# Hybrid decoder layer on eight cores: the third adaLN sum is moved ahead of column 2 on VectorE, the row constants to the end of the early loads, and two query tiles ahead of a weight split on ScalarE

## The chip, the cores and the metric

The kernel runs as one program on all eight cores of one Trainium2 chip, two dies of four cores. Each core computes one block of 128 tokens of the output and repeats for it what it needs of the tokens before. There is no exchange between cores. The time is the device time of the slowest core in microseconds, as a median over runs.

A core has TensorE (PE: matmuls; PEld are its weight loads), VectorE (DVE), ScalarE (ACT), GpSimd (POOL) and the queue of SyncE (SP), which here issues nearly all DMAs. Each engine takes its own instructions strictly in the order of the program and waits at semaphores, so an instruction that waits holds up everything behind it on that engine.

## The reference, cut to what matters

```python
mod = jax.nn.silu(c) @ w_ada[l] + b_ada[l]
shift, scale, gate = jnp.split(mod, 3, axis=-1)
h = rmsnorm(x, norm_w[l]) * (1.0 + scale[:, None, :]) + shift[:, None, :]
proj = h @ w_in[l]
aq, ak, av, az, mq, mk, mv, mo, mz, mi, mf, ga, gm = jnp.split(proj, split_idx, axis=-1)
...
y_att = (att * jax.nn.silu(az)) @ w_att_branch[l]
mq = jax.nn.silu(causal_conv(mq, conv_q[l]))
mk = jax.nn.silu(causal_conv(mk, conv_k[l])) * (M_HEAD_DIM ** -0.5)
hm = mlstm_chunkwise(mq, mk, mv, i_pre, logf)
...
merged = jax.nn.sigmoid(ga) * y_att + jax.nn.sigmoid(gm) * y_m
x = x + gate[:, None, :] * (merged @ w_out[l])
return rmsnorm(x, final_norm_w)
```

The sequence is 1024 tokens, the model 1024 wide, all in float32. What counts here is the beginning: the conditioning vector `c` gives a scale and a shift for each of the 1024 channels (adaLN), the normed `x` is scaled and shifted to `h`, and `h` is multiplied by the mLSTM key weights (`k0`, `k1`: 512 columns each) for all tokens and by the mLSTM query weights (`mq0`, `mq1`) for the core's own 128.

## The kernel before

**Splitting.** A float32 product is made of three passes on float32r parts: high by high, low by high, high by low (lines 464 to 466, `passes`). ScalarE makes the high part of a weight unit (`split_high`, line 374, `w_hi<-raw`), VectorE subtracts it to get the low part (`split_low`, line 380). A weight chunk of 1024 by 512 comes in four units of 512 KB. A ring of eight slots holds them, four for each half; a chunk's units can be loaded when the chunk that used the same half before has been consumed.

**Early loads.** SP issues, in this order: the eight blocks of `x` (`x_in`, 512 KB each) with adaLN tile 0 among them, unit 0 of `k0`, then adaLN tiles 1 to 7 (`ada_tile`, 1 MB each, `load_ada`) with units 1, 2 and 3 of `k0` behind tiles 2, 4 and 6. Tiles 0 to 3 have slots of their own; tile `j` from 4 on waits until column `j - 4` is done (`mod_full`). Behind tile 2 and unit 1 stand six waits for all of `x` to have left PSUM (`bank_free`), and then two small loads, `rows_k` and `sel` (lines 425 and 426), whose place in SBUF is that of `x_in`. All later loads stand behind these.

**The adaLN columns.** Channel tile ("column") `j` of 128 channels needs a sum over the 1024 elements of `silu(c)` times tile `j`. For columns 0 to 2 TensorE makes it (`mod_sums`, line 496) and VectorE copies it (`move_rows`, line 1258). For columns 3 to 7 VectorE makes it by nine instructions (`ada_sum`, lines 1269, 1272 and 1276). Two buffers `acc` are used in turn. Then TensorE turns the sum into a column (`mod_columns`, line 508; it raises `mod_full`), and VectorE makes scale and shift from it (`mod_vectors`, lines 1290 to 1293).

**The k0 loop.** For each column `k` ScalarE applies scale and shift to both halves of 512 tokens (line 873) and takes the high part (line 876), VectorE takes the low part (`h_low`, line 1313), and TensorE runs nine matmuls a half into six PSUM banks (three key tiles). `MODS_AFTER` says behind which half-column TensorE makes which `mod_columns`. Before the loop TensorE runs `WARM_UP` matmuls of no use but to be busy (line 653). On VectorE the order per column from 3 on is `ada_sum(j)`, `h_low(j - 1)`, `mod_vectors(j)`, and for even `j` `split_low` of a unit of `k0`.

**After the loop.** TensorE makes the gate rows (line 686), key tile 3, and the query tiles (`query_tiles`, line 540): `mq0` as two tiles `mq00` and `mq01` at once, then `mq10` and `mq11` of `mq1` one after the other. `mq10` uses the PSUM banks of `mq00` and `mq11` those of `mq01`; ScalarE empties them (`query_in`, lines 900 and 902). Key tile 4, the first of `k1`, uses the banks of `mq10`. The loads of `k1` take the slots that `mq0` leaves. ScalarE's order is: two units of `k1` split, `query_in(0)`, `query_in(1)`, two units of `k1`, `key_out(2)` (line 892), `query_in(2)`, `query_in(3)`. VectorE makes the low parts of `k1` (all four) and then the row work that starts with the copy `m_row`, the convolution of the queries, and that of the keys (line 1355).

**GpSimd** sums the adaLN gate (`gate_sums`, lines 1208 to 1214) in four steps once the row work has given `m_bc` (line 976); each step frees a slot, and SP's loads of chunk `kv` wait for them (`gate_stepped`). Behind these stand the loads of `aq0` and all that follows.

## Time and profile before

| | us |
|---|---|
| median of 3 runs | 400.69 (400.08 to 415.64) |
| profiled execution, its own time | 401.31 |
| span of its slowest core, core 2 | 399.0 |
| spans of the eight cores | 388.3 to 399.0 |
| PE, DVE, ACT, POOL busy in the span | 352.2, 288.7, 247.8, 55.4 |
| moved by DMA | 75.70 MB, mean 190 GB/s |

The span runs from the first to the last instruction of a core; the execution's own time holds 2.3 us more. Busy times overlap, so their sum says nothing of the end. Times in the rows below are microseconds from the span's start, of core 2 where no other is named.

### The profile page before, as it was taken

Reading aid. Unit: us, or ns where it says so; the run is one execution under the profiler, and the core shown is the slowest. Engines: PE = TensorE matmul, PEld = TensorE weight load, DVE = VectorE, ACT = ScalarE, POOL = GpSimd, SP = SyncE. Lnnn points to the kernel's source line nnn. Section 1 sums busy time; section 2 is a strip of 40 time slices with the busy share of each in tenths; the row PEclk is TensorE's granted clock in tenths of the full one; section 3 lists DMA queues with packets and bytes.
Section 4 is the critical chain, followed back from the end, with each engine's and each line's share of the span. In section 5 each row is a group of like instructions: output and inputs, shape, how many; then the busy total and the mean of one; then the engine's idle time right before and its main releaser. Section 6 shows DMA issues by size and latency. Waiting matters only on the chain.

```text
span 399.0 us, 5024 instructions; the slowest of 8 cores (388.3 to 399.0 us)
## 1 busy us (share of the span) xinstructions
PE 352.2 (88%) x1832; PEld 290.8 (73%) x1832; DVE 288.7 (72%) x434; ACT 247.8 (62%) x363; POOL 55.4 (14%) x64
## 2 busy tenths in 40 slices
PE   0588798998599999999888969999999999979882
PEld 0566587777598888878666748888888888966672
DVE  0384989837469998699877996376586755959975
ACT  3485645444465646977547987595797645558631
POOL 3230000300000889910000000000000000010000
PEclk9899899999989999999989989999999999989998
DMA  7998942106829211177899985337548966899901
GB/s 189 315 331 260 320 170 91 53 0 162 260 69 283 71 55 53 53 168 245 225 295 254 311 294 159 101 111 209 162 145 253 296 206 206 259 313 329 253 7 53
DMA packets 27634, 75.70 MB, mean 190 GB/s; under 512 B 2901, under 2 KB 11093, under 8 KB 26074
## 3 DMA queue, kind: packets, MB, share of 16 engines
q1 hardware_dynamic: 27322, 74.85, 62.3%
q10 hardware_dynamic: 288, 0.52, 0.4%
q8 instruction: 15, 0.25, 0.3%
q14 instruction: 9, 0.07, 0.1%
HBM read 74.84 MB, written 0.52 MB: 189 GB/s over the span
## 4 chain that ended last, share of the span: by engine, by line
PE 59%; issue 11%; DMA 10%; DVE 10%; SPq 7%; ACT 2%; POOL 0%; DVEq 0%; POOLq 0%; ACTq 0%
PE pp L464 15%; PE pp L466 15%; PE pp L465 15%; DMA raw<-weights 7%; SPq L409 4%; DMA x_in<-x 4%; PE pp L540 3%; PE pp L571 3%; SPq L400 2%; DVE keys L1355 2%; PE pp L601 2%; DVE acc L1272 2%; DVE x_lo L1559 1%; DVE w_lo L380 1%; PE pp L686 1%
## 5 line engine op out<-in xcount | busy, mean ns | idle before, releaser
L380 DVE TENSOR_TENSOR w_lo<-raw,w_hi 128x1024 fp32r<-128x1024 f32 x88 | 103.0, 1219 | 16.0 <-ACT w_hi L374 15.2
L374 ACT ACTIVATE w_hi<-raw 128x1024 fp32r<-128x1024 f32 x88 | 88.8, 1052 | 33.5 <-DMA raw<-weights 32.1
L464 PE MATMUL pp<-ht_hi,w_hi 128*128 128x512 f32 x128 | 51.9, 406 | 1.3 <-DVE ht_lo L1313 1.2
L464 PE MATMUL pp<-w_hi,ho_hi 128*128 128x512 f32 x104 | 44.1, 424 | 8.3 <-DVE w_lo L380 8.0
L466 PE MATMUL pp<-ht_hi,w_lo 128*128 128x512 f32 x128 | 50.4, 394 | 0.0
L465 PE MATMUL pp<-ht_lo,w_hi 128*128 128x512 f32 x128 | 50.3, 393 | 0.0
L466 PE MATMUL pp<-w_hi,ho_lo 128*128 128x512 f32 x104 | 43.1, 414 | 0.0
L465 PE MATMUL pp<-w_lo,ho_hi 128*128 128x512 f32 x104 | 42.7, 411 | 0.0
L464 PEld LDWEIGHTS pp<-w_hi,ho_hi 128*128 128x128 f32 x104 | 20.7, 199 | 15.8 <-issue 10.2
L1355 DVE SCALAR_TENSOR_TENSOR keys<-pp,vec,keys 128x1021 f32<-128x1021 f32 (+2 forms) x24 | 30.8, 1282 | 0.9
L464 PEld LDWEIGHTS pp<-ht_hi,w_hi 128*128 128x128 f32 x128 | 24.5, 191 | 6.8 <-issue 1.7
L466 PEld LDWEIGHTS pp<-ht_hi,w_lo 128*128 128x128 f32 x128 | 24.3, 190 | 5.3
L465 PEld LDWEIGHTS pp<-ht_lo,w_hi 128*128 128x128 f32 x128 | 24.5, 191 | 4.7
L464 PE MATMUL pp<-at_hi,x_hi 128*128 128x512 f32 x64 | 25.5, 398 | 0.2 <-DVE x_lo L1559 0.2
L466 PE MATMUL pp<-at_hi,x_lo 128*128 128x512 f32 x64 | 24.9, 390 | 0.0
L465 PE MATMUL pp<-at_lo,x_hi 128*128 128x512 f32 x64 | 24.9, 390 | 0.0
L466 PEld LDWEIGHTS pp<-w_hi,ho_lo 128*128 128x128 f32 x104 | 20.5, 197 | 5.1
L465 PEld LDWEIGHTS pp<-w_lo,ho_hi 128*128 128x128 f32 x104 | 20.8, 200 | 4.6
L873 ACT ACTIVATE xt<-xt,shift,scale 128x512 f32<-128x512 f32 x16 | 12.9, 808 | 17.6 <-DVE scale L1293 17.5
L481 PE MATMUL pp<-vec,x_in 128*128 128x128 f32 x64 | 11.1, 344 | 14.1 <-DVE x_in L1280 14.0
L540 PE MATMUL pp<-h_own,raw 128*128 128x132 f32 x128 | 16.8, 296 | 5.4 <-ACTq L906 4.2
L481 PEld LDWEIGHTS pp<-vec,x_in 128*128 128x128 f32 x64 | 9.9, 183 | 15.1 <-issue 10.9
(260 smaller groups left out, 703.8 us busy)
## 6 DMA issues: line engine op xcount, KB each, us to landing
raw<-weights SPq DMA_DIRECT2D x96, 512.0 KB, 6.4
ada_tile<-ada SPq DMA_DIRECT2D x12, 1024.0 KB, 11.3
x_in<-x SPq DMA_DIRECT2D x8, 512.0 KB, 13.9
x<-x SPq DMA_DIRECT2D x8, 512.0 KB, 11.2
aside_raw<-weights SPq DMA_DIRECT2D x4, 512.0 KB, 8.5
fin_w<-final_w SPq DMA_DIRECT2D x1, 512.0 KB, 8.0
res<-x SPq DMA_DIRECT2D x1, 512.0 KB, 8.7
vec<-vec_pack ACTq DMA_DIRECT2D x1, 256.0 KB, 3.4
```

Source lines behind the costliest of these rows:

```text
L374: act.activation(w_hi[s][:, :, :], raw[s][:, :, :], ACT.Copy).then_inc(hi_made, 1)
L380: dve.tensor_tensor(w_lo[s][:, :, :], raw[s][:, :, :], w_hi[s][:, :, :].bitcast(F32), ALU.subtract).then_inc(lo_made, 1)
L400: sp.dma_start(raw[s][:, :, :], weights[UNIT_ROW[name] + q]).then_inc(slot_loaded[s], 16)
L409: sp.dma_start(x2[:, :, n, :], x_v[:, n, :].rearrange("p (d c) -> p d c", c=P)).then_inc(x_loaded[n], 16)
L464: pe.matmul(o, lh, rh, start=first, stop=False)
L465: pe.matmul(o, lh, rl, start=False, stop=False)
L466: return pe.matmul(o, ll, rh, start=False, stop=last)
L481: ins = pe.transpose(bank(BANKS[f"xt{n}"][half])[:, j * P:(j + 1) * P], x_in[:, n, (4 * half + j) * P:(4 * half + j + 1) * P], ident)
L540: ins = pe.matmul(bank(BANKS[name][tile])[:, 0:LEAD + P], raw[s][:, k % 2, w], h_own[:, k, :], start=(k == 0), stop=(k == KT - 1))
L571: ins = pe.matmul(bank(BANKS[name][n // 4])[:, (n % 4) * P:(n % 4 + 1) * P], keys[:, h % 2, f, n * P:(n + 1) * P], query[:, 2 * h + f, :], ...
L873: act.activation(h, h, ACT.Identity, scale=scale[:, k:k + 1], bias=shift[:, k:k + 1]).then_inc(h_made, 1)
L1355: dve.scalar_tensor_tensor(out=k[:, late:], in0=wide(f"key{c}")[:, 0:S - late], scalar=col(V_CK, 4 * c + j), in1=k[:, late:], op0=ALU.mult ...
```

## The change

Four edits. SP issues the small loads `rows_k` and `sel` after adaLN tile 7, with their six waits, so that tile 3 follows unit 1 of `k0` at once. VectorE makes the sum of column 3 before it copies the rows of column 2 (`SUMS` keeps the counts), takes `h_low(0)` ahead of `mod_vectors(1)`, and in the loop takes `split_low` ahead of `mod_vectors(j)`. TensorE runs 8 warm-up matmuls in place of 12, with `mod_columns(1)` after the second, and `mod_columns(4)` half a column later. ScalarE takes `query_in(0)` and `query_in(1)` ahead of all four splits of `k1`.

```diff
-MODS_AFTER = {(1, 0): 3, (2, 0): 4, (3, 1): 5, (4, 1): 6, (5, 1): 7}
+MODS_AFTER = {(1, 0): 3, (2, 1): 4, (3, 1): 5, (4, 1): 6, (5, 1): 7}
 TILED_MODS = 3
-WARM_UP = 12
+WARM_UP = 8
...
+SUMS = (0, 1, 3, 2, 4, 5, 6, 7)
+def rows_before(j):
+    return sum(1 if n < TILED_MODS else ADA_STEPS for n in SUMS[:SUMS.index(j)])
 def rows_made(j):
-    return j + 1 if j < TILED_MODS else TILED_MODS + ADA_STEPS * (j + 1 - TILED_MODS)
+    return rows_before(j) + (1 if j < TILED_MODS else ADA_STEPS)
...
                 if j % 2 == 0:
                     load("k0", j // 2, j // 2 + 1)
-                if j == 2:
-                    for b in range(6):
-                        sp.wait_ge(bank_free[b], ...)
-                    sp.dma_start(rows_k[:, :], row_pack).then_inc(rows_loaded, 16)
-                    sp.dma_start(sel[:, :], selectors).then_inc(rows_loaded, 16)
+            for b in range(6):
+                sp.wait_ge(bank_free[b], ...)
+            sp.dma_start(rows_k[:, :], row_pack).then_inc(rows_loaded, 16)
+            sp.dma_start(sel[:, :], selectors).then_inc(rows_loaded, 16)
...
-            for _ in range(WARM_UP):
+            for n in range(WARM_UP):
+                if n == 2:
+                    mod_columns(1)
                 pe.matmul(bank(MOD_BANKS[0])[:, 0:P], ident, ident, start=True, stop=True)
-            mod_columns(1)
...
-            split_high(act, "k1", range(2))
             query_in(0)
             query_in(1)
-            split_high(act, "k1", range(2, UNITS))
+            split_high(act, "k1")
...
             split_low(dve, "k0", (0,))
+            h_low(0)
             mod_vectors(1)
-            h_low(0)
+            ada_sum(3)
             move_rows(2)
             h_low(1)
             mod_vectors(2)
             split_low(dve, "k0", (1,))
-            for j in range(TILED_MODS, KT):
+            h_low(2)
+            mod_vectors(3)
+            for j in range(4, KT):
                 ada_sum(j)
                 h_low(j - 1)
-                mod_vectors(j)
                 if j % 2 == 0:
                     split_low(dve, "k0", (j // 2,))
+                mod_vectors(j)
```

On SP, before, from unit 1 of `k0` (`raw_114`) on; `ada_tile_144` to `147` are the four slots of adaLN tiles, `147` that of tile 3:

```order
L400 DMA raw_114<-weights 128x1024
L425 DMA rows_k<-row_pack 32x36
L426 DMA sel<-selectors 4x512
L406 DMA ada_tile_147<-ada 128x2048
L406 DMA ada_tile_144<-ada 128x2048
L400 DMA raw_115<-weights 128x1024
```

The same place on SP now:

```order
L408 DMA raw_114<-weights 128x1024
L414 DMA ada_tile_147<-ada 128x2048
L414 DMA ada_tile_144<-ada 128x2048
L408 DMA raw_115<-weights 128x1024
L414 DMA ada_tile_145<-ada 128x2048
```

Tile 3 now stands directly behind unit 1; the two small loads have moved behind tile 7.

On VectorE, before, from the low part of unit 0 of `k0` (`w_lo_121`) to the first instruction of the sum of column 3 (it reads `ada_tile_147`); `ht_lo` is `h_low`, `mod_t`, `shift` and `scale` are `mod_vectors`, and the copy into `acc_150` is `move_rows(2)`:

```order
L380 TENSOR_TENSOR w_lo_121<-raw_113,w_hi_129 128x1024
L1290 TENSOR_TENSOR mod_t<-pp,vec 128x1
L1291 TENSOR_TENSOR shift<-pp,vec 128x1
L1293 SCALAR_TENSOR_TENSOR scale<-mod_t,vec 128x1
L1313 TENSOR_TENSOR ht_lo<-xt,ht_hi 128x512 x2
L1258 COPY acc_150<-pp 128x256
L1313 TENSOR_TENSOR ht_lo<-xt,ht_hi 128x512 x2
L1290 TENSOR_TENSOR mod_t<-pp,vec 128x1
L1291 TENSOR_TENSOR shift<-pp,vec 128x1
L1293 SCALAR_TENSOR_TENSOR scale<-mod_t,vec 128x1
L380 TENSOR_TENSOR w_lo_122<-raw_114,w_hi_130 128x1024
L1269 TENSOR_SCALAR acc_152<-ada_tile_147,silu_c 128x256
```

The same place on VectorE now:

```order
L388 TENSOR_TENSOR w_lo_121<-raw_113,w_hi_129 128x1024
L1318 TENSOR_TENSOR ht_lo<-xt,ht_hi 128x512 x2
L1295 TENSOR_TENSOR mod_t<-pp,vec 128x1
L1296 TENSOR_TENSOR shift<-pp,vec 128x1
L1298 SCALAR_TENSOR_TENSOR scale<-mod_t,vec 128x1
L1274 TENSOR_SCALAR acc_152<-ada_tile_147,silu_c 128x256
L1274 TENSOR_SCALAR acc_153<-ada_tile_147,silu_c 128x256
L1277 SCALAR_TENSOR_TENSOR acc_152<-ada_tile_147,silu_c,acc_152 128x256
...
L1281 TENSOR_TENSOR acc_152<-acc_152,acc_153 128x256
L1263 COPY acc_150<-pp 128x256
L1318 TENSOR_TENSOR ht_lo<-xt,ht_hi 128x512 x2
```

The whole sum of column 3 has moved ahead of the copy `acc_150`, which column 2 waits for.

On ScalarE, before, from the last row function (`row_e`) to the table load of `key_out(2)`; `w_hi_133` to `136` are the four units of `k1`, `xq` and `query` are `query_in`:

```order
L955 ACTIVATE row_e<-row_e 32x128
L374 ACTIVATE w_hi_133<-raw_117 128x1024
L374 ACTIVATE w_hi_134<-raw_118 128x1024
L900 ACTIVATE xq<-pp 128x262
L902 ACTIVATE query<-pp,vec 128x128 x2
L900 ACTIVATE xq<-pp 128x262
L902 ACTIVATE query<-pp,vec 128x128 x2
L374 ACTIVATE w_hi_135<-raw_119 128x1024
L374 ACTIVATE w_hi_136<-raw_120 128x1024
L892 ACT_TABLE_LOAD
```

The same place on ScalarE now:

```order
L961 ACTIVATE row_e<-row_e 32x128
L906 ACTIVATE xq<-pp 128x262
L908 ACTIVATE query<-pp,vec 128x128 x2
L906 ACTIVATE xq<-pp 128x262
L908 ACTIVATE query<-pp,vec 128x128 x2
L382 ACTIVATE w_hi_133<-raw_117 128x1024
L382 ACTIVATE w_hi_134<-raw_118 128x1024
L382 ACTIVATE w_hi_135<-raw_119 128x1024
L382 ACTIVATE w_hi_136<-raw_120 128x1024
L898 ACT_TABLE_LOAD
```

The first two query tiles leave PSUM ahead of the splits of units 0 and 1, not behind them.

## Rows read from the trace of the kernel before

**Rows 1.** Timeline of VectorE: start, time, engine, line, tiles [idle before, releaser].

```profile
36.69 0.42 DVE L1258 COPY acc<-pp 128x256 f32<-128x256 f32 x1 [2.93 <-PE pp L496]
...
40.75 0.61 DVE L1269 TENSOR_SCALAR acc<-ada_tile,silu_c 128x256 f32<-128x256 f32 x2
...
44.11 1.28 DVE L1313 TENSOR_TENSOR ht_lo<-xt,ht_hi 128x512 fp32r<-128x512 f32 x2
45.31 0.15 DVE L1290 TENSOR_TENSOR mod_t<-pp,vec 128x1 f32<-128x1 f32 x1
...
64.00 0.61 DVE L1269 TENSOR_SCALAR acc<-ada_tile,silu_c 128x256 f32<-128x256 f32 x2
```

**Rows 2.** Timeline of ScalarE, column 2: first scaling and second high part.

```profile
39.73 0.82 ACT L873 ACTIVATE xt<-xt,shift,scale 128x512 f32<-128x512 f32 x1 [3.34 <-DVE scale L1293]
...
41.94 0.63 ACT L876 ACTIVATE ht_hi<-xt 128x512 fp32r<-128x512 f32 x1
```

**Rows 3.** Timeline of TensorE, before and in the k0 loop.

```profile
33.30 0.47 PE L464 MATMUL pp<-ht_hi,w_hi 128*128 128x512 f32 x1 [1.20 <-DVE ht_lo L1313]
...
44.24 0.79 PE L508 MATMUL pp<-ones,acc 128*128 128x1 f32 x4 [2.85 <-DVE acc L1276]
...
67.49 0.61 PE L508 MATMUL pp<-ones,acc 128*128 128x1 f32 x4 [1.00 <-DVE acc L1276]
```

**Rows 4.** Timeline of SP on core 2: the issue of tiles 3 and 4.

```profile
29.70 0.83 SPq L406 DMA_DIRECT2D ada_tile<-ada  x2
```

**Rows 5.** DMA issues of core 2, 29.69 to 30.08 us (tile 3): KB, us to landing.

```profile
ada_tile<-ada SPq DMA_DIRECT2D x1, 1024.0 KB, 8.5
```

**Rows 6.** Timeline of SP on core 6: the same issue.

```profile
29.13 0.83 SPq L406 DMA_DIRECT2D ada_tile<-ada  x2
```

**Rows 7.** DMA issues of core 6, 29.1 to 29.48 us (tile 3).

```profile
ada_tile<-ada SPq DMA_DIRECT2D x1, 1024.0 KB, 5.9
```

**Rows 8.** Windows of core 2: length, busy of each engine, clock, DMA share, GB/s.

```profile
30.00:32.00 2.00, 2.00 (x20) 2.00 (x19) 0.51 (x1) 1.57 (x3) 0.00 (x0) 1.00 0.51 187
40.00:48.00 8.00, 5.15 (x19) 3.92 (x18) 7.93 (x22) 4.69 (x8) 0.00 (x0) 0.79 0.99 311
```

**Rows 9.** The same of core 6, 30 to 32 us.

```profile
30.00:32.00 2.00, 1.68 (x16) 1.59 (x15) 0.33 (x4) 1.00 (x2) 0.00 (x0) 1.00 0.97 327
```

**Rows 10.** The same of core 0, 40 to 48 us.

```profile
40.00:48.00 8.00, 5.15 (x24) 4.01 (x25) 7.87 (x23) 4.25 (x7) 0.00 (x0) 1.00 0.98 282
```

**Rows 11.** Timeline of TensorE at the query tiles of mq0 and of mq10.

```profile
97.43 7.44 PE L540 MATMUL pp<-h_own,raw 128*128 128x132 f32 x64 [1.16 <-DVEq L1359]
...
109.22 5.51 PE L540 MATMUL pp<-h_own,raw 128*128 128x132 f32 x32 [4.20 <-ACTq L906]
```

**Rows 12.** Timeline of ScalarE at the same place.

```profile
103.60 1.06 ACT L374 ACTIVATE w_hi<-raw 128x1024 fp32r<-128x1024 f32 x1 [3.15 <-DMA raw<-weights]
...
108.12 0.37 ACT L900 ACTIVATE xq<-pp 128x262 f32<-128x262 f32 x1
...
110.29 2.00 ACT L374 ACTIVATE w_hi<-raw 128x1024 fp32r<-128x1024 f32 x2 [0.19 <-ACT query L902]
112.31 1.28 ACT L892 ACT_TABLE_LOAD   x1
...
114.83 0.39 ACT L900 ACTIVATE xq<-pp 128x262 f32<-128x262 f32 x1 [0.17 <-PE pp L540]
```

**Rows 13.** DMA issues, 104.8 to 105.5 us: unit 3 of k1, issued at 104.90.

```profile
raw<-weights SPq DMA_DIRECT2D x1, 512.0 KB, 5.3
```

**Rows 14.** Timeline of VectorE: first instruction behind the low parts of k1.

```profile
114.91 0.21 DVE L1423 COPY m_row<-pp 1x64 f32<-1x64 f32 x1 [1.17 <-PE pp L714]
```

**Rows 15.** Timeline of GpSimd: what precedes the first gate sum.

```profile
129.16 0.47 POOL L1200 TENSOR_TENSOR dec<-m_bc,vec 128x128 f32<-128x128 f32 x1 [53.00 <-ACT m_bc L976]
```

**Rows 16.** Waits of SP, 110 to 180 us: in total, times, longest.

```profile
SPq L400 <- POOL gate_acc L1214: 50.9, 4, 19.7
```

**Rows 17.** The page's slices of the span: DMA busy share in tenths, 40 slices.

```profile
DMA  7998942106829211177899985337548966899901
```

More of the change, by code:

```diff
@@ L420, in _ @@
                     load("k0", j // 2, j // 2 + 1)
-                if j == 2:
-                    for b in range(6):
-                        sp.wait_ge(bank_free[b], max(BANK_USE[f"xt{n}", b] for n in range(NB) if b in BANKS[f"xt{n}"]) + 1)
-                    sp.dma_start(rows_k[:, :], row_pack).then_inc(rows_loaded, 16)
-                    sp.dma_start(sel[:, :], selectors).then_inc(rows_loaded, 16)
+            for b in range(6):
+                sp.wait_ge(bank_free[b], max(BANK_USE[f"xt{n}", b] for n in range(NB) if b in BANKS[f"xt{n}"]) + 1)
+            sp.dma_start(rows_k[:, :], row_pack).then_inc(rows_loaded, 16)
+            sp.dma_start(sel[:, :], selectors).then_inc(rows_loaded, 16)
             sp.dma_start(w_gf[:, :, :], w_gates).then_inc(small_loaded, 16)
@@ L1270, in ada_sum @@
                     else:
-                        dve.wait_ge(acc_made, rows_made(j - 1) + k - 1)
+                        dve.wait_ge(acc_made, rows_before(j) + k - 1)
                         ins = dve.scalar_tensor_tensor(out=a, in0=ada_tile[s][:, k, :], scalar=silu_c[:, k:k + 1], in1=a,
@@ L1274, in ada_sum @@
                     ins.then_inc(acc_made, 1)
-                dve.wait_ge(acc_made, rows_made(j - 1) + KT)
+                dve.wait_ge(acc_made, rows_before(j) + KT)
                 dve.tensor_tensor(acc[j % 2][0][:, :], acc[j % 2][0][:, :], acc[j % 2][1][:, :], ALU.add).then_inc(acc_made, 1)
```

## Prediction

> **What bounds the kernel now.** I read the busy times first: TensorE is busy in 88% of the span, so what can be won is its idle time and the work behind it. The timeline of TensorE then shows where it waits. In the k0 loop it waits twice for sums that VectorE makes, 2.85 us at 44.24 (sum of column 3) and 1.00 us at 67.49 (sum of column 7) [rows 3]. At the query tiles it waits 4.20 us at 109.22 for ScalarE to empty the banks of the first two [rows 11], and the 32 matmuls behind that wait take 5.51 us where 64 of the same took 7.44, so 3.72 would do: 1.8 us more went to a lower clock. VectorE in turn stands idle for 2.93 us before the copy of column 2 [rows 1], while 3.36 us of summing for column 3 (40.75 to 44.11) still lie ahead of it. These three places are what the change touches.
>
> **The k0 loop.** VectorE is through with what now stands ahead of the sum of column 3 by 33.8 at the latest (36.69 less 2.93 [rows 1]), so the sum begins when tile 3 has landed. It lands at 38.2 now, issued at 29.70 and 8.5 us under way [rows 4, 5], after a stretch in which the DMA engines of core 2 were half idle (share 0.51 [rows 8]). On core 6 the same issue came at 29.13, the engines stayed full (0.97 [rows 9]), and it landed 5.9 us later, at 35.0 [rows 6, 7]. With the row constants gone from ahead of it, tile 3 is issued long before 28 us and queues behind the other early loads, so the engines don't run dry: I take core 6's 35.0. No wait at all (33.8) and today's 38.2 are the bounds.
>
> The first idle stretch is therefore filled only in part. From 35.0 the chain on VectorE is: sum 3.36, copy 0.34, low parts of column 1 1.20 (44.11 to 45.31 [rows 1]), vectors of column 2 0.34, so 40.25. ScalarE needs 2.84 us for a column (39.73 to 41.94 + 0.63 [rows 2]), 43.1, and the second low part follows: the vectors of column 3 start at 43.8, now 45.31. From here each column costs VectorE 3.36 + 1.20 + 0.34 = 4.9, columns 4 and 6 also 1.2 for a split (L380 in the profile's list of groups): 43.8 + 0.34 + 6.1 + 4.9 + 6.1 = 61.2 for the start of the sum of column 7, now 64.00 [rows 1]. That is **2.8 us**; 1.3 of it comes because VectorE waits less for TensorE's columns than on its way from 45.31 to 64.00 now. TensorE's last wait for VectorE [rows 3] ends as much earlier, and the loop behind it is TensorE's own work.
>
> What could take of this: TensorE starts the loop some 1.8 us earlier (31.5, not 33.30 [rows 3]), because the low part of column 0 no longer waits for column 1's vectors. Its two half-columns and the eight small matmuls between need about 5.3 of the 8.1 us that it is busy from 33.30 on, so it is done at 36.8 and waits for the copy until 38.8: the earlier start gains nothing and leaves a wait of 2.0 us. After the wait of 2.85 us core 2's clock was 0.79 on the mean of 40 to 48 us, part of the time at the lower of its two levels (1.2 and 2.4 GHz) [rows 8]; on core 0 TensorE was busy for the same 5.15 us and the clock stayed at 1.00 [rows 10]. A fall would cost TensorE the 1.8 us of rows 11, VectorE then waits for column 4 (asked at 49.9, there at 50.6), and 2.0 us are left of the 2.8. Both happen, so I take **2.4**; with the bounds of the landing the term lies between -1.2 (38.2 and a fall) and 4.0 (33.8).
>
> Costed at nothing: the four warm-up matmuls dropped (TensorE waits behind them anyway); the split ahead of the vectors for columns 4 and 6, which delays ScalarE by 1.2 but is covered by the next sum (3.36 against ScalarE's 2.84; without that cover up to 1.2 each); the two small loads, read only after the loop, whose two issues now stand ahead of the five small ones and of mq0's loads, which wait for column 4 anyway.
>
> Here a rule of the Trainium skill speaks against counting on order: "DMA: Bandwidth & Descriptors", section "Queues, rings and completion order", says that completion is not first-in first-out per issuing engine. If tile 3 passed others and came by 33.8, this term would be 4.0 instead of 2.8, if x was passed over, less; no row here shows such a landing.
>
> **The query tiles.** In today's times, without the first gain: mq0 ends at 97.43 + 7.44 = 104.87 [rows 11]. ScalarE has been free since 100.45 (103.60 less 3.15 [rows 12]), so the first tile's exit starts at 104.9 and not at 108.12; TensorE went on 1.10 us after that start (109.22), now at 106.0. The wait shrinks from 4.2 to 1.1 us, near the 1.16 after which the 64 matmuls ran at full speed, so mq10 takes 3.72: done at 109.7, mq11 at 113.5. Today, by the same count, 118.5.
>
> Two new waits cap that. First, key tile 4 needs the banks of mq10, and ScalarE empties them only after all four splits and the table load. Unit 3 of k1 lands at 104.90 + 5.3 = 110.2 [rows 13]; its split ends at 111.3 (now 112.29 [rows 12]); table load and key activation take 2.35 (112.31 to 114.83 less 0.17), the tile's exit 1.1: TensorE can go on at 114.8. So its gain is **3.7**, with a wait of 1.2 us in place of the old one. ScalarE's table load stands in that path with 1.28 us [rows 12]. "ScalarE: Activation LUTs", section "What ACT_TABLE_LOAD costs", of the Trainium skill puts a switch at about 2.66 us with its drain; by that figure the gain would be an estimated 2.3, but the row stands, since the next instruction could follow at once.
>
> Second, VectorE: the low parts of k1 end 1.0 us earlier, and the row work behind them, which waited 1.17 us for TensorE at 114.91 [rows 14], no longer waits: **2.2**. The convolved queries, the row maxima `m_bc` and with them GpSimd's start at 129.16 [rows 15] hang on VectorE. GpSimd's four gate sums are what SP waits for, 50.9 us in total [rows 16], before the last of kv and everything behind it can be loaded. So from about 170 us on the loads come 2.2 earlier, not 3.7. From there the DMA engines are busy for 70 us with digits 7, 7, 8, 9, 9, 9, 8 in slices of 10 us [rows 17]; the first two leave some room for loads that TensorE itself frees earlier. I take **2.5**, nearest to VectorE's end; the bounds are 1.0 (the split alone) and 3.7.
>
> **The sum.** 2.4 + 2.5 = 4.9. The profiled execution took 401.31, which becomes 396.4. It stood 0.62 above the median of the runs; from 400.69 I predict **395.8 us**.
>
> **Rivals.** (a) Both ends are reached: tile 3 is there in time and the loads follow TensorE. 4.0 + 3.7 = 7.7, 393.0 us. For it: TensorE's busy share of 88%, so that what frees it counts most. Against: both caps above are rows. (b) The query-tile gain is given back: if the loads between 170 and 240 us go at the rate of eight cores reading at once, an earlier start lands no earlier. Only 2.4 is left, 398.3. For it: the full slices; against: the two slices at 7, and that every core's demand moves with its own gain. (c) The change doesn't do what it says: tile 3 lands no sooner than now, at 38.2, the sum fills none of the idle time but stands ahead of column 2. -1.2 + 2.5, 399.4 us. For it: nearly all early loads are ahead in the queue; against: core 6. (d) Slower: one mechanism, the sum of column 3 as a plug on VectorE. Copy, low parts and vectors of column 2 queue behind it, and TensorE behind these, so every microsecond of tile 3's landing past 35.0 is paid in full. It decides from a landing at 39.9, where the 4.9 are used up; at 42 the time is 402.9. For it: tile 3 is now issued while x is still landing, with all eight cores loading; against: core 2 with its pause still had it at 38.2.
>
> **How the numbers follow.** Forecast 0.55, (a) 0.16, (b) 0.16, (c) 0.09, (d) 0.04. The range is from 392.0 (a, with 1 us for the run to run spread) to 400.0 (c), which leaves out (d) and the tails. A measurement of this kernel can tell about 2%, 8 us, from no change. Faster than 392.7 needs (a) and a little more: 0.10. Slower than 408.7 needs far more than (d) gives: 0.02. Within 2%: 0.88.
>
> **What would show it.** Tile 3's sum starts near 35 us and the vectors of column 3 near 44; TensorE's wait of 2.85 at 44.24 is gone and one of about 2 stands at 36.8 before column 2; the wait that now ends at 67.49 ends near 65. The query tile mq10 starts within 1.2 us after mq0 and takes 3.7; a new wait of about 1 us stands before key tile 4; GpSimd's first masking comes 4 to 5 us earlier, at 124 to 125. The prediction is wrong if tile 3's landing is far from 35, if mq10 still runs at the lower clock, or if the stretch from 170 to 240 us takes longer than now.

## The result and the profile after

| | before | changed |
|---|---|---|
| median of the runs side by side | 406.16 us (4 runs) | 401.78 us (4 runs) |
| undisturbed runs | 400.08, 400.69 | 393.96, 395.32 |
| ratio of these, 95% interval | | 0.9855 (0.9813 to 0.9897) |
| profiled execution, span of its slowest core (core 2) | 401.31, 399.0 | 395.32, 392.9 |
| spans of the eight cores in it | 388.3 to 399.0 | 384.6 to 392.9 |

In part of the runs of every kernel some cores of one die or both showed a lower granted clock and longer spans, which lifts both medians and puts 401.78 above the range of the prediction; everything below leaves these runs and cores out and calls the others undisturbed. So taken the change is worth 5.8 us (1.45% of 400.4), and 394.6 stands where 395.8 was forecast.

**The k0 loop, VectorE.** Timeline of VectorE, core 2 of the changed kernel (start, duration, engine, line, operation, count, in brackets the idle time before and what ended it; lines of the changed kernel are 4 to 8 higher than before):

```profile
34.94 0.62 DVE L1274 TENSOR_SCALAR acc<-ada_tile,silu_c 128x256 f32<-128x256 f32 x2 [3.03 <-DMA ada_tile<-ada]
38.31 0.42 DVE L1263 COPY acc<-pp 128x256 f32<-128x256 f32 x1
43.78 0.15 DVE L1295 TENSOR_TENSOR mod_t<-pp,vec 128x1 f32<-128x1 f32 x1
50.36 0.16 DVE L1295 TENSOR_TENSOR mod_t<-pp,vec 128x1 f32<-128x1 f32 x1 [0.46 <-PE pp L514]
61.65 0.62 DVE L1274 TENSOR_SCALAR acc<-ada_tile,silu_c 128x256 f32<-128x256 f32 x2
110.02 0.21 DVE L1431 COPY m_row<-pp 1x64 f32<-1x64 f32 x1
```

The sum of column 3 now begins at 34.94, but it waits 3.03 us for tile 3: VectorE was free at 31.9. The copy of column 2, now behind it, comes 1.6 us later than in [rows 1]; the rest of those rows comes earlier: the sum of column 3 5.8 us, its vectors 1.5, the sum of column 7 2.35. The last row has no wait before it, where [rows 14] had 1.17.

**TensorE**, timeline of the same core, with the first gate matmul at 74.37:

```profile
38.78 0.61 PE L514 MATMUL pp<-pick,acc 128*128 128x1 f32 x4 [2.14 <-DVE acc L1263]
65.16 0.61 PE L514 MATMUL pp<-ones,acc 128*128 128x1 f32 x4 [0.98 <-DVE acc L1281]
74.37 0.44 PE L692 MATMUL pp<-ht_hi,w_g 128*100 128x512 f32 x1
95.10 7.44 PE L546 MATMUL pp<-h_own,raw 128*128 128x132 f32 x64 [1.16 <-DVEq L1367]
103.32 3.84 PE L546 MATMUL pp<-h_own,raw 128*128 128x132 f32 x32 [0.63 <-ACTq L912]
107.23 3.87 PE L546 MATMUL pp<-h_own,raw 128*128 128x132 f32 x32
112.09 0.47 PE L470 MATMUL pp<-ht_hi,w_hi 128*128 128x512 f32 x1 [0.88 <-ACTq L912]
```

The wait of 2.85 us at 44.24 is gone and one of 2.14 stands before column 2. The gates come 2.33 us earlier (76.70 before). Between `mq0` and `mq10` 0.63 us are waited where it was 4.20 [rows 11], the 32 matmuls take 3.84 and not 5.51, and a new wait of 0.88 stands before key tile 4.

**ScalarE and GpSimd**, timelines of the same core:

```profile
102.19 0.39 ACT L906 ACTIVATE xq<-pp 128x262 f32<-128x262 f32 x1 [4.07 <-PE pp L546]
104.38 3.02 ACT L382 ACTIVATE w_hi<-raw 128x1024 fp32r<-128x1024 f32 x3 [0.19 <-ACT query L908]
107.66 1.06 ACT L382 ACTIVATE w_hi<-raw 128x1024 fp32r<-128x1024 f32 x1 [0.26 <-DMA raw<-weights]
108.73 1.28 ACT L898 ACT_TABLE_LOAD   x1
110.03 1.06 ACT L898 ACTIVATE keys<-keys 128x1024 f32<-128x1024 f32 x1
178.83 1.04 ACT L898 ACTIVATE keys<-keys 128x1024 f32<-128x1024 f32 x1
```

```profile
124.27 0.46 POOL L1205 TENSOR_TENSOR dec<-m_bc,vec 128x128 f32<-128x128 f32 x1 [50.44 <-ACT m_bc L981]
```

The exit of the first tile starts with the end of its matmuls, three splits run back to back (their units had landed), and the table load stands before the key activation, as forecast. GpSimd's start came from 129.16 [rows 15] to 124.27.

**Where the gain stands**, worked out from the timelines of TensorE in both profiles (differences of starts in us, mean of the eight cores):

| stretch | before | changed | difference |
|---|---|---|---|
| start to the gate matmuls | 76.46 | 74.47 | -2.0 (core 2: -2.3) |
| gates to `mq0` | 20.73 | 20.74 | 0 |
| `mq0` to key_query(0) | 34.31 | 29.44 | -4.9 (core 2: -4.4) |
| key_query(0) to key_query(3) | 55.02 | 55.88 | +0.9 |
| key_query(3) to the end | 210.24 | 208.85 | -1.4 |

key_query(0) to (3) are the query-by-key products of the four heads. The last row lies between 207.4 and 210.3 in all profiles of this study, highest in the kernel before, and is not counted as a gain of the change. The same matmul comes 6.0 us earlier on the mean at key_query(3), 6.3 at 240 us, still 6.4 at 346, and 7.4 at the end. On core 2 the stretch as a whole is no shorter (212.7 and 212.9): 1.0 us is lost by 240 us, and 0.9 won at a wait of TensorE at 352 us (2.27 before, with the clock falling after it at 355.1; 1.34 at 347 now, no fall), which no part of the change touches. The profile of before is also a long one: its eight spans have a mean of 396.8, where all runs have 395.0.

### The profile page after: what moved, and what is told of

Its sections match the earlier page's. It is cut to its first block, busy times and chain, and to the rows that moved or that the text cites. A ratio compares the mean times of both kernels' runs of the same rounds, so it can differ in the third digit from the quotient of the medians.

```text
span 392.9 us, 5008 instructions; the slowest of 8 cores (384.6 to 392.9 us)
## 1 busy us (share of the span) xinstructions
PE 350.2 (89%) x1824; PEld 287.1 (73%) x1824; DVE 289.2 (74%) x434; ACT 247.5 (63%) x363; POOL 55.4 (14%) x64
## 4 chain that ended last, share of the span: by engine, by line
PE 46%; DVE 20%; issue 11%; DMA 11%; SPq 8%; ACT 2%; POOL 0%; DVEq 0%; POOLq 0%; ACTq 0%
PE pp L470 13%; PE pp L471 12%; PE pp L472 12%; DMA ada_tile<-ada 6%; DMA raw<-weights 5%; SPq L417 4%; DVE keys L1363 4%; DVE acc L1277 2%; DVE w_lo L388 2%; SPq L408 2%; PE pp L607 2%; DVE query L1381 2%; PE pp L546 2%; DVE x_lo L1567 1%; SPq L421 1%
## 5 line engine op out<-in xcount | busy, mean ns | idle before, releaser
L470 PE MATMUL pp<-w_hi,ho_hi 128*128 128x512 f32 x104 | 43.3, 416 | 9.0 <-DVE w_lo L388 8.9
L472 PE MATMUL pp<-w_hi,ho_lo 128*128 128x512 f32 x104 | 42.1, 405 | 0.0
L487 PE MATMUL pp<-vec,x_in 128*128 128x128 f32 x64 | 11.7, 353 | 13.5 <-DVE x_in L1285 13.5
L879 ACT ACTIVATE xt<-xt,shift,scale 128x512 f32<-128x512 f32 x16 | 12.9, 809 | 16.0 <-DVE scale L1298 15.8
L1217 POOL TENSOR_TENSOR ada_tile<-ada_tile 128x1024 f32<-128x1024 f32 (+2 forms) x12 | 18.5, 1545 | 0.9
## 6 DMA issues: line engine op xcount, KB each, us to landing
ada_tile<-ada SPq DMA_DIRECT2D x12, 1024.0 KB, 11.6
```

Of the source, the lines that this page charges most:

```text
L470: pe.matmul(o, lh, rh, start=first, stop=False)
L472: return pe.matmul(o, ll, rh, start=False, stop=last)
L487: ins = pe.transpose(bank(BANKS[f"xt{n}"][half])[:, j * P:(j + 1) * P], x_in[:, n, (4 * half + j) * P:(4 * half + j + 1) * P], ident)
L879: act.activation(h, h, ACT.Identity, scale=scale[:, k:k + 1], bias=shift[:, k:k + 1]).then_inc(h_made, 1)
L1217: pool.tensor_tensor(tile[:, 0:n, :], tile[:, 0:n, :], tile[:, n:2 * n, :], ALU.add).then_inc(gate_stepped, 1)
```

## The experiments

Times are in us. "Span" is the mean over all cores on undisturbed dies in all runs of a kernel, with its standard error; the kernel before has 395.0 ± 0.3 (152 spans). The kernels ran in three groups of four, each group with its own runs of the kernel before (395.3, 394.8 and 394.9).

| kernel | spans | span | against before | undisturbed runs |
|---|---|---|---|---|
| changed (both times) | 44 | 389.3 ± 0.4 | -5.7 | 393.96, 395.32 |
| query tiles only | 20 | 390.8 ± 0.8 | -4.2 | 396.94 |
| loop only | 40 | 391.6 ± 0.5 | -3.4 | 396.57 to 398.24 (3) |
| row constants early | 52 | 390.3 ± 0.5 | -4.7 | 395.85 to 397.70 (5) |
| gate sum first | 16 | 397.1 ± 0.9 | +2.2 | none |
| tile 3 ahead of unit 1 | 16 | 387.6 ± 0.6 | -7.4 | 392.93 |
| gap filled | 12 | 389.8 ± 0.8 | -5.1 | 394.80 |
| exit first | 20 | 389.4 ± 0.7 | -5.6 | none |
| loads late | 32 | 389.2 ± 0.5 | -5.8 | 396.63 |
| tile 3 ahead of tile 2 | 24 | 386.7 ± 0.7 | -8.3 | 391.93, 392.31 |
| the same, and the key first | 16 | 386.1 ± 0.8 | -8.8 | none |
| vectors first | 24 | 390.1 ± 0.7 | -4.9 | 397.11 |

### The two parts, each alone

```diff
 (kernel before)
-            split_high(act, "k1", range(2))
             query_in(0)
             query_in(1)
-            split_high(act, "k1", range(2, UNITS))
+            split_high(act, "k1")
```

> The kernel before with only ScalarE's order at the query tiles changed. Theory: the two terms are independent, and the whole change's 5.8 us is 2.3 from the k0 loop and 3.5 from the query tiles. Then this kernel runs 3.5 us under the kernel before (ratio 0.991), the query tile mq10 starts within 1.1 us after mq0 and takes 3.9, and TensorE's wait of 2.85 at 44.24 stays as it was. Rival, the prediction's own size of this term: 2.5 us (0.994), because GpSimd's gate sums end only 2.2 earlier. Rival, the loads from 170 to 240 us give it back: ratio 0.999 or more, with longer waits of TensorE in that stretch.

Measured: 396.94 in its one undisturbed run, span -4.2. Rows of TensorE, core 4:

```profile
96.51 7.44 PE L540 MATMUL pp<-h_own,raw 128*128 128x132 f32 x64 [1.17 <-DVEq L1358]
104.73 3.84 PE L540 MATMUL pp<-h_own,raw 128*128 128x132 f32 x32 [0.63 <-ACTq L906]
```

The same picture as in the changed kernel. `mq0` to key_query(0) takes 29.2 on its four undisturbed cores in the profile: this part alone brings the whole 5 us there. At key_query(3) these cores are 4.4 us ahead of the mean of before, 4.1 without the 0.3 they already have at the gates. The first theory's size fits; the prediction's 2.5 is too small by 1.7 in the spans (two standard errors), and giving it all back is excluded.

```diff
 (changed kernel)
+            split_high(act, "k1", range(2))
             query_in(0)
             query_in(1)
-            split_high(act, "k1")
+            split_high(act, "k1", range(2, UNITS))
```

> The changed kernel with ScalarE's order at the query tiles put back to that of before, so that only the k0 loop's part is left. Theory: 2.3 us under the kernel before (ratio 0.994); TensorE's last wait for VectorE ends near 65.2, the query tiles wait 4.2 us as before. Rival, the gain comes from the clock alone (whether TensorE falls to its lower level near 40 us): then cores that fell show no gain at the gates and cores that did not fall show 2 us more. Rival, the two parts only pay together, because the loads behind both come at their own rate: ratio 0.998 or more.

Measured: ratio 0.9913 (0.9839 to 0.9987), span -3.4. The gates come at 74.9 on the mean, 1.5 earlier than before. That the clock makes the gain is refuted: the two cores whose clock did not fall near 40 us (0 and 3) reached the gates 38.7 and 38.9 after their sum of column 3 began, the others 39.2 to 40.8. Cores that fell are still 1.3 ahead at the gates of the six that fell in the kernel before, cores that did not fall 2.2 ahead of the two there. A fall takes some of the gain away; it does not make it. Both parts alone add up to 7.6, 1.9 more than together. 1.1 us of that has a place: with the loop part alone the second unit of `k1` lands 8.8 us after `mq0`'s start instead of 9.9 (mean of eight cores), and the wait before `mq10` shrinks from 4.4 to 3.3, which the other part removes anyway. The rest is within the standard errors, and its cause stays open.

### Tile 3's landing

```diff
 (changed kernel)
                     load("k0", j // 2, j // 2 + 1)
+                if j == 2:
+                    ... (the six waits, rows_k, sel)
-            ... (the same behind the loop over j)
```

> The changed kernel with the row constants and selectors loaded ahead of tile 3 again, all else as changed. Theory (the prediction's cap by tile 3's landing): tile 3 lands near 38.2, its sum stands ahead of column 2 on VectorE, vectors of column 3 come 3.3 us later (47.0), the first term turns from 2.3 into -1, and the kernel is 2.5 us under the kernel before (ratio 0.994), 3.3 slower than the changed one. Rival, the place of the loads does not matter, because VectorE's and TensorE's waits absorb it: as the changed kernel, ratio 0.986.

Measured: ratio 0.9893 (0.9837 to 0.9948), span 1.0 over the changed kernel, a third of what the theory said, since tile 3 lands late on five cores only. VectorE of core 0 and of core 4:

```profile
37.45 0.61 DVE L1275 TENSOR_SCALAR acc<-ada_tile,silu_c 128x256 f32<-128x256 f32 x2 [5.44 <-DMA ada_tile<-ada]
```

```profile
34.75 0.61 DVE L1275 TENSOR_SCALAR acc<-ada_tile,silu_c 128x256 f32<-128x256 f32 x2 [2.56 <-DMA ada_tile<-ada]
```

Core 0 reaches the gates at 77.19, core 4 at 74.16: 39.7 and 39.4 after these starts. The plug is shown core by core, and its price at the gates is one for one; what was mis-sized is how much the place of the row constants moves the landing (1.7 us on the mean, not 3.3). With this landing the new order on VectorE brings next to nothing: the gates come at 76.3 on the mean, 0.2 earlier than before. What the early landing would bring with VectorE's old order no run shows; there VectorE reached this sum only at 40.75, 2.5 us after tile 3's old landing.

```diff
 (changed kernel)
-                if j % 2 == 0:
+                if j % 2 == 0 and j > 2:
                     load("k0", j // 2, j // 2 + 1)
+                if j == 3:
+                    load("k0", 1, 2)
```

> The changed kernel with tile 3 loaded ahead of unit 1 of k0 (512 KB) and not behind it. In the changed kernel the gate matmuls start 39 us after the sum of column 3 on all eight cores, so each microsecond of tile 3's landing should count in full until VectorE is free (31.9 on core 2). Theory: tile 3 lands 1.5 to 2.5 us earlier (32.5 to 33.5), its sum starts there, TensorE's wait of 2.1 at 36.65 shrinks to under 1, the gates come 1.5 to 2 earlier than in the changed kernel, and the time is 392.9 (ratio to the kernel before 0.981). Rival, the first term is already at its end because a later wait of TensorE for column 7 sets the loop: ratio 0.986 as the changed kernel. Rival, unit 1 of k0 now comes too late for its split and gives the gain back.

Measured: the sum starts at 33.8 on the mean (35.0 in the changed kernel), the gates come at 72.9 (74.5), the span is 1.7 lower, one undisturbed run at 392.93. The theory holds; a later wait of TensorE did not take it.

```diff
-            for j in range(1, KT):
+            for j in (1, 3, 2):
                 load_ada(j)
+            load("k0", 1, 2)
+            for j in range(4, KT):
+                load_ada(j)
                 ...
```

> The changed kernel with tile 3 loaded ahead of tile 2 and of unit 1 of k0. With the 512 KB of unit 1 out of the way the sum of column 3 began 1.4 us earlier on the mean of the eight cores and the gates came 1.6 earlier. Theory (each microsecond of the landing counts until VectorE is free at 31.9): tile 3 lands near 31 us, its sum starts at 32.0 to 32.5, TensorE no longer waits before column 2, tile 2 comes at about 33.5 and costs TensorE at most 0.5, and the gates come 2.5 to 3 us earlier than in the changed kernel: 1 to 1.5 under the kernel with unit 1 moved, ratio to the kernel before 0.978. Rival, TensorE's own work is the loop's bound from here on: it starts at 31.0 and is busy for about 40.3 of the 43.5 us, so the gates come no earlier than 71.3. Rival, tile 2's later landing stops TensorE and its clock falls, and the gain is lost: ratio 0.982 or more.

Measured: 391.93 and 392.31, ratio 0.9783 (0.9723 to 0.9844). VectorE of core 2:

```profile
31.63 0.16 DVE L1301 SCALAR_TENSOR_TENSOR scale<-mod_t,vec 128x1 f32<-128x1 f32 x1
31.71 0.62 DVE L1277 TENSOR_SCALAR acc<-ada_tile,silu_c 128x256 f32<-128x256 f32 x2
```

TensorE of core 2:

```profile
33.07 1.07 PE L505 MATMUL pp<-ada_tile,c_wide 128*32 128x256 f32 x16
36.26 0.50 PE L517 MATMUL pp<-pick,acc 128*128 128x1 f32 x4
70.78 0.44 PE L695 MATMUL pp<-ht_hi,w_g 128*100 128x512 f32 x1
```

The sum follows column 1's vectors without a wait, on all eight cores; tile 2, now behind it, is in time for TensorE's sums at 33.07 (four other cores are idle for 0.3 to 0.5 us there); TensorE does not wait before column 2 at 36.26; no core's clock falls between 19 and 100 us. Means of the eight cores over the four kernels: sum starts at 36.7, 35.0, 33.8, 32.7, gates at 76.3, 74.5, 72.9, 71.9. About 1 us per us, until VectorE's own work ahead of the sum sets its start.

### The clock after the new wait

```diff
 (changed kernel)
                     if (k, half) == (0, 1):
+                        pe.wait_ge(mod_step, 5)
+                        for _ in range(16):
+                            pe.matmul(bank(MOD_BANKS[1])[:, 0:P], ident, ident, start=True, stop=True)
                         mod_columns(2)
```

> The changed kernel with 16 warm-up matmuls of 0.13 us between the first two half-columns of the k0 loop and column 2, where TensorE waits 2.1 us on core 2. Theory: what TensorE loses to the lower clock after that wait is small, since the cores that did not fall there reach the gates 38.9 us after the sum's start and those that fell 39.1 to 40.5; no core falls between 38 and 41 us, and the time is 0.3 to 1 us under the changed kernel (ratio to before 0.984). Rival, the prediction's price (0.8 on every core that falls), same size, so only the trace tells the two apart: which cores gain. Rival, the extra matmuls hold column 2 up and the time is the same or longer.

Measured: 394.80, span 389.8, no difference from the changed kernel. The 16 matmuls took 3.73 us, not 2.1 (TensorE of core 3; a call is two records, which the expectation's 0.13 overlooked), so column 2 came late:

```profile
36.55 3.73 PE L684 MATMUL pp<-vec 128*128 128x128 f32 x32
40.12 0.50 PE L515 MATMUL pp<-pick,acc 128*128 128x1 f32 x4
```

As a timing it therefore tells little, but it gives the price of a fall: without one the gates come 29.6 to 29.7 us after the sum of column 4 starts (cores 0 to 5 here; cores 5 and 7 of the changed kernel, which did not fall). The six cores of the changed kernel that fell needed 29.9 to 30.6, and the two that fell first (38.8 and 38.7, cores 4 and 6) lost 0.75 more before that sum. A fall costs 0.2 to 1.6 us, 0.8 on the mean of the six, where the prediction had 0.8.

### What is behind the query tiles

```diff
 (changed kernel)
-            key_out(2)
             query_in(2)
+            key_out(2)
```

> The changed kernel with the third query tile's exit ahead of the table load and the key activation on ScalarE. Theory: the new wait of up to 1.1 us before key tile 4 goes, key_query(0) starts up to 0.9 earlier, but VectorE's row work and GpSimd's gate sums start no earlier, so the loads of kv follow no earlier and TensorE gives most of it back in a wait for them: 0 to 0.4 us under the changed kernel (ratio 0.985). Rival, TensorE's gain goes through whole: 0.9 us (ratio 0.983). Rival, the key activation 1.1 us later holds up VectorE's convolution of the third key tile and key tile 6 behind it: ratio over 0.988.

Measured: span 389.4, no difference. On core 2 key tile 4 starts without a wait at 110.87, and key tile 6 gets one:

```profile
142.62 0.47 PE L470 MATMUL pp<-ht_hi,w_hi 128*128 128x512 f32 x1 [1.06 <-DVEq L1367]
```

It waits for banks that VectorE empties with the convolution of a key tile. key_query(0) comes 0.7 earlier (28.8 after `mq0`) and 0.8 is lost again by key_query(3): the third theory's mechanism at a smaller price. The new wait of 0.88 is thus worth nothing by itself.

```diff
 (changed kernel)
+                if name == "aq0":
+                    sp.dma_start(pad[:, :], inv_freq).then_inc(padded, 16)
+                    sp.wait_ge(padded, 16)
                 load(name)
```

> The changed kernel with one small load of its own (128 bytes) ahead of aq0's four loads, whose landing SP waits for, so that aq0 and what is behind it is issued 2 to 3 us later. The prediction's cap (the loads behind GpSimd's gate sums set the time from 170 us on) expects the full delay, 2 to 3 us over the changed kernel (ratio 0.992). Theory now: TensorE's waits from 180 to 240 us are for VectorE's low parts, which stand behind work on TensorE's own key_query results; aq0's last unit lands 2 to 3 us before it is wanted, so the delay costs under 1 us (ratio 0.986 to 0.988).

Measured: span 389.2, no difference. `aq0` is issued 2.7 to 4.1 us later after the last gate sum. On core 2 it lands no later for that (last unit 11.6 us after the gate sums, 11.8 in the changed kernel). On others it does, and TensorE waits. TensorE of core 6, loads late (the view of the first row ends at 184, after 15 of 32 matmuls), and then of core 6, changed kernel:

```profile
182.33 1.91 PE L582 MATMUL pp<-query,keys 128*128 128x128 f32 x15 [2.05 <-ACT keys L903]
192.11 0.47 PE L475 MATMUL pp<-w_hi,ho_hi 128*128 128x512 f32 x1 [0.36 <-DVE w_lo L389]
```

```profile
181.82 3.73 PE L577 MATMUL pp<-query,keys 128*128 128x128 f32 x32
194.13 0.47 PE L470 MATMUL pp<-w_hi,ho_hi 128*128 128x512 f32 x1 [2.97 <-DVE w_lo L388]
```

This is where the loads reach TensorE: ScalarE's last key activation stands behind the four splits of `aq0`, and key_query(3) needs it. But a wait of 2.05 there only takes the place of one that comes anyway, for VectorE's low parts of `aq1` (2.97 becomes 0.36): on this core some 2 us of lateness are taken back, which the prediction did not see. The test is weaker than planned, since of the later issue only 1.4 us is left at the landing (last unit, counted from GpSimd's first masking, mean of the six undisturbed cores) and 0.7 at key_query(3), which is made up by the matmul at 201 us.

```diff
 (kernel with tile 3 ahead of tile 2)
-            split_high(act, "aq0")
+            split_high(act, "aq0", range(2))
             key_out(7)
+            split_high(act, "aq0", range(2, UNITS))
```

> The same, and on ScalarE the last key activation ahead of the last two splits of aq0, behind which it stands in the changed kernel. There TensorE's key_query(3) starts within 0.2 us of that activation's end on five of eight cores and waits 0.1 to 0.5 us on three (0.6 and 1.2 in the kernel with the earlier tile): this is where the loads behind GpSimd's gate sums reach TensorE. Theory: these waits go, the activation ends 1 us or more ahead of key_query(3) on all cores, and the time is 0.3 to 1 us under the kernel without this edit. Rival, TensorE's next wait (VectorE's low parts of aq1, 2.1 us at 189.4) ends as before and takes it back: no difference. In both cases this is the fastest of all kernels, ratio 0.975 to 0.978.

Measured: span 386.1 ± 0.8 against 386.7 ± 0.7. On its two undisturbed cores in the profile the activation ends 1.9 and 2.7 us ahead of key_query(3), so the waits go; whether the time does cannot be told. That fits the loads' room but does not prove it.

```diff
 (changed kernel)
-            mask_own(0)
             gate_sums(0)
+            mask_own(0)
```

> The changed kernel with GpSimd's first gate sum ahead of its first masking, since its tile has landed at 113.8 while the masking waits until 124.3. Theory (GpSimd's stream is what lets only part of TensorE's gain through to the loads): the four sums end about 8 us earlier, the loads behind kv are issued 3 to 5 us earlier (the banks they go to are freed by TensorE then), and the kernel is 1 to 2 us faster than the changed one (ratio 0.982). Rival, the loads from 170 to 240 us are paced by the DMA engines or by TensorE's own slots: the sums end earlier and the time stays, ratio 0.986. Rival, slower: GpSimd at work from 114 to 123 us holds VectorE's row work up, and everything behind the row maxima comes later: ratio 0.990 or more.

Measured: span 397.1, 7.8 over the changed kernel. `mq0` to key_query(0) takes 37.9 and not 29.4. The first gate sum ends 8 to 12 us earlier, but the fourth 3 us later (at 168.7 to 169.6 us; 166.1 in the changed kernel). VectorE of core 3, then GpSimd:

```profile
112.67 1.91 DVE L1381 SCALAR_TENSOR_TENSOR query<-xq,vec,query 128x128 f32<-128x128 f32 x6
114.88 7.43 DVE L1381 SCALAR_TENSOR_TENSOR query<-xq,vec,query 128x128 f32<-128x128 f32 x6
122.30 1.47 DVE L1443 TENSOR_TENSOR_SCAN row_m<-row,row_g 4x128 f32<-4x128 f32 x1
```

```profile
116.14 3.60 POOL L1213 TENSOR_TENSOR ada_tile<-ada_tile,silu_c 128x2048 f32<-128x2048 f32 x1 [41.20 <-DMA ada_tile<-ada]
119.83 4.48 POOL L1217 TENSOR_TENSOR ada_tile<-ada_tile 128x1024 f32<-128x1024 f32 x3
```

Six instructions that took 1.91 us take 7.43 when GpSimd works beside them: one of them runs from 116.19 to 119.90, the length of GpSimd's first. The Trainium skill has this rule: "SBUF — State Buffer", section "SBUF: two separate sides", says that a VectorE instruction with two SBUF inputs and a GpSimd instruction that reads SBUF exclude each other for their whole length. The trace agrees with it (3.71 against 3.60 us). TensorE then waits 5.84 us for the row work. The slower rival was right by its mechanism; its "0.990 or more" put the floor of the price 6 us too low. So this run does not answer what it was made for; the run with the late loads does.

### The edit costed at nothing, and the changed kernel again

```diff
 (changed kernel)
                 h_low(j - 1)
+                mod_vectors(j)
                 if j % 2 == 0:
                     split_low(dve, "k0", (j // 2,))
-                mod_vectors(j)
```

> The changed kernel with VectorE's split of k0's units 2 and 3 behind the vectors of columns 4 and 6 again. The prediction costed this edit at nothing (the next sum covers ScalarE's delay): then the gates come as in the changed kernel, ratio 0.986. Rival, read from the changed trace: VectorE waits 0.46 us for column 4 behind the split at 50.36; without the split ahead it waits 1.6 and the split comes on top, so the sum of column 5 and the gates come 1 to 1.2 us later, ratio 0.989. Rival, the split ahead cost up to 1.2 us for column 6, where nothing was waited for: the gates come earlier, ratio 0.984.

Measured: the gates at 74.5 on the mean as in the changed kernel; span 390.1, 0.8 ± 0.8 over it. On the five cores whose clock did not fall near 40 us the sum of column 5 comes 6.1 after that of column 4, as on the two such cores of the changed kernel; on the other three the wait for column 4 (1.77 on core 6) and the split add up to 7.5 to 7.9, where the changed kernel's fallen cores have 6.4 to 7.0. Nothing, then, except where the clock fell, and there the edit saves about 1 us. The fewer warm-up matmuls and the two moved `mod_columns` have no run of their own.

> The changed kernel once more, as the measure for the other kernels of this row: ratio to the kernel before 0.985 (5.8 us), the gates on the mean of the eight cores at 74.5 us, key_query(0) at 124.6.

Measured: span 389.6 ± 0.7 (20 spans), key_query(0) at 124.7 and the gates at 74.3 on its six undisturbed cores: the first profile was no exception.

## Why the prediction was right, and where it was wrong

**Tile 3 and the first term: right, 0.4 too large on the mean.** Landing 35.0 forecast, 34.9 on core 2 and 35.0 on the mean. Vectors of column 3 43.8, measured 43.78. Sum of column 7 61.2, measured 61.65; the 0.46 us are the wait for column 4 that the fall of the clock brings, forecast as a possibility with 0.7. TensorE done with two half-columns at 36.8, waiting 2.0: measured 36.65 and 2.14. The term was 2.4; core 2 shows 2.3, the mean 2.0. The bound of 33.8 for no wait at all was too late: VectorE was free at 31.9, and with tile 3 ahead of tile 2 the gates come 4.6 us earlier than before, more than the 4.0 of that bound. Rival (c)'s price of -1.2 at a landing of 38.2 also holds: carried on from the kernel with the row constants early (36.7 and 76.3) at 1 us per us, the gates come at 77.8, 1.3 later than before. Rival (d)'s mechanism is the plug shown there; a landing at 39.9, from which it decides, was not reached (latest start 38.8, core 5 of that kernel).

**The query tiles at TensorE: right in kind, too small.** `mq10` started 0.8 us after `mq0` (forecast 1.1) and took 3.84 (3.72), the wait before key tile 4 was 0.88 (1.2). That makes 4.4 on core 2 and 4.9 on the mean, where 3.7 stood: on other cores the old wait had been as long as 5.2, and the 32 matmuls behind it had taken 5.9 on the mean, not 5.5.

**The cap behind them: this step failed.** The prediction let only 2.5 us of the query tiles' gain through, near VectorE's 2.2, because VectorE's row work and GpSimd's sums, and with them the loads from 170 us on, would gain only that. About 4.0 came through: key_query(3) starts 6.0 us earlier on the mean of the eight cores, of which 2.0 are the loop's. Less these 2.0, the path that the prediction named gains, on the mean: 3.0 at VectorE's `m_row` and at GpSimd's first masking (2.6 on core 2), 3.0 at the issue of `aq0`, 3.5 at the landing of its last unit, 3.6 at the end of ScalarE's last key activation and 4.0 at key_query(3). So VectorE's gain itself was put too low (0.4 of the missing 0.8 is `k1`'s last unit, which lands 12.5 us after `mq0`'s start instead of 12.9), the four loads were under way for less time (11.1 us from the first issue to the last landing, 11.7 before), and the last part is room: before the change the activation ended 1.2 us ahead of key_query(3) on the mean, now 0.8. That room was uneven, 2.7 us on core 5 and 0.14 on cores 1 and 2, so on the core that the prediction was read from there was next to none. ScalarE and TensorE of core 2, kernel before:

```profile
185.06 1.04 ACT L892 ACTIVATE keys<-keys 128x1024 f32<-128x1024 f32 x1
186.24 3.81 PE L571 MATMUL pp<-query,keys 128*128 128x128 f32 x32
```

Behind key_query(3) stands the wait of about 2 us for VectorE's low parts, which takes up what is waited for earlier, as the run with the late loads shows. So the cap cost TensorE's 4.9 only 0.9 us on the mean (key_query(0) to key_query(3)); by the prediction's argument it would have cost 2.4, since a larger gain at TensorE would have been worth nothing behind it. The query part alone shows 4.2 in the spans. The term is mis-sized by 1.5. With the first term at 2.0 instead of 2.4 that makes 6.0 at key_query(3) where 4.9 was forecast; the runs gave 5.8, the spans 5.7. That the sum is off by only 1.1 is in part luck: the first term came out 0.4 below the forecast, the second 1.5 above it.

Missed as well, though without effect on the sum, is that the loop part alone shortens the wait before `mq10` by 1.1, by an earlier landing of `k1`. The forecast should have asked for the room of those loads on every core, which the trace of before holds, and not only for their gain on one. The stretch from 170 to 240 us, on which rival (b) rested, did not get longer on the mean: from key_query(3) to the same matmul at 240 us it is 0.3 shorter. On core 2 it is 1.0 longer, so one core by itself would have spoken for (b).

**The table load: as its row.** It took 1.28 us again with the key activation 0.02 behind it. The gain of 2.3 worked out from "ScalarE: Activation LUTs", section "What ACT_TABLE_LOAD costs", in the Trainium skill would have been the worse estimate.

**The range.** 394.6 and the interval of the ratio (393 to 396 from 400.4) are in it. The median of all four runs, 401.78, is not.

## What to carry to other kernels

When an instruction is moved ahead on an engine that works in order, find the arrival it will wait for: here every microsecond of one load's landing was paid in full at the gates, and a few lines of load order (tile 3 ahead of tile 2: 392.1 us, ratio 0.9783) were worth another 2.5 us, more than any other edit tried on the changed kernel. Before a gain is capped by a slower stream beside it, measure that stream's room at the place where it is wanted, on every core. GpSimd's idle time is not free for work that runs beside VectorE's critical instructions.

## What was not expected of the hardware

**The clock.** Whether it fell after the wait before column 2 does not follow the length of that wait: TensorE of core 5 was idle for 2.53 us and kept its level, core 1 was idle for 1.55 and fell at 39.6. Windows of core 2 and core 5 of the changed kernel (us, busy time and count of each engine, granted clock, DMA share, GB/s):

```profile
40.00:48.00 8.00, 8.00 (x32) 6.50 (x31) 6.81 (x18) 6.50 (x9) 0.00 (x0) 0.81 0.95 290
```

```profile
40.00:48.00 8.00, 8.00 (x39) 6.67 (x38) 6.81 (x20) 6.35 (x9) 0.00 (x0) 1.00 0.92 340
```

TensorE is busy for all 8 us on both; at clock 0.81 it got through 32 instructions of the profile, at 1.00 through 39.

**The loads.** A later issue did not always mean a later landing: on core 2 of the kernel with late loads the four loads of `aq0`, issued 2.7 us later, were through 11.6 us after the last gate sum, not 11.8, since they landed 1.2 to 1.3 us apart where it had been 1.2 to 2.7. On the mean of six cores 1.4 us of the delay remained. And small loads passed a large one on the same queue: in the changed kernel tile 7 was issued at 43.73 and landed at 51.63, three small loads issued behind it from 45.11 on landed at 50.32 to 51.38. That agrees with the rule of "DMA: Bandwidth & Descriptors", section "Queues, rings and completion order", in the Trainium skill, which the prediction cited and for which it had no row. The large loads of the changed kernel (`x_in`, adaLN tiles, weights), tile 3 among them, landed in their order of issue all the same.
